# Dealing the convolution's filler products to the units of differential attention by their length

## What was changed

The weights of the units in the filler's schedule become nine less the number of key tiles. A unit of the 16 meta rows now gets 24 filler matmuls; row blocks 0 to 7 get 21, 18, 15, 12, 9, 6, 3 and 0. The sum stays 432 a layer, 216 for each pair. In the first pair, chunks now end after 24, 48, ..., 216 matmuls of a running count that stands, at the ends of units 0 to 15, at 24, 48, 69, 90, 108, 126, 141, 156, 168, 180, 189, 198, 204, 210, 213, 216. In the second pair the same shares come in the opposite order, and the count over units 20 to 35 goes 3, 6, 12, 18, 27, 36, 48, 60, 75, 90, 108, 126, 147, 168, 192, 216. The third tap moves from two steps behind the chunk to one, so that all three stand in one step of VectorE.

```diff
@@ -566,7 +566,7 @@
             SB_CHUNKS = CONV_SB * CHUNK_N
             ALL_CHUNKS = CONV_W_TILES * CHUNK_N
             SB_FILL = filler_ends([1] * (S + 2), SB_CHUNKS, 3 * KD)
-            DF_FILL = filler_ends([1] * U, ALL_CHUNKS - SB_CHUNKS, 3 * KD)
+            DF_FILL = filler_ends([TILES - len(key_tiles(i)) for _, i, _ in UNITS], ALL_CHUNKS - SB_CHUNKS, 3 * KD)
 
             def rows_of(s):
                 return N_META if s["key"] == XT else P
@@ -1417,7 +1417,7 @@
                             maxima(u, 1)
                         if 0 <= u - 1 < U:
                             difference(u - 1)
-                        taps_due(DF_FILL, u, SB_CHUNKS, (1, 1, 2))
+                        taps_due(DF_FILL, u, SB_CHUNKS, (1, 1, 1))
```

## The computation

```python
proj = h @ w_in[l]                      # 1040 x 1024 by 1024 x 3072
# differential attention, for a block of 128 query rows and all keys up to it
s1 = q1 @ k1.T * scale; s2 = q2 @ k2.T * scale
a = softmax(mask(s1)) - lam * softmax(mask(s2))
out = rms_norm(a @ v, norm_g) * (1 - lam_init)
# gated convolution: cb, cc, ch are 3 x 512 columns of proj
u = cc * ch
conv = sum(conv_w[j] * shifted(u, j) for j in range(3))
y_conv = cb * conv
mix = concatenate([y_sb, y_diff, y_conv]) @ w_out[l]
```

## Where the time went without the edit

| | before |
|---|---|
| time, median of 3 | 2241.24 us (2240.94 to 2243.44) |
| profiled execution, its time | 2237.94 us |
| its span | 2235.9 us |
| PE busy | 1754.9 us, 78% |
| DVE busy | 1215.4 us, 54% |
| ACT busy | 835.6 us, 37% |
| POOL busy | 626.3 us, 28% |
| mean granted TensorE clock | 0.87 |
| differential stage of the first layer | about 390 to 610 us of the span |

### One profiled run, no edit

One profiled execution on the slowest core, in us unless ns is written; L12 is line 12 of the kernel. 1 busy time (PEld: TensorE's weight loads), 2 busy tenths in 40 slices (PEclk: granted clock), 3 DMA queues, 4 the chain that ended last, 5 costly groups with the idle time before them and its releaser, 6 DMA issues. The chain is left out here.

```text
span 2235.9 us, 34433 instructions
## 1 busy us (share of the span) xinstructions
PE 1754.9 (78%) x10508; PEld 1510.5 (68%) x10509; DVE 1215.4 (54%) x2340; ACT 835.6 (37%) x1818; POOL 626.3 (28%) x796
## 2 busy tenths in 40 slices
PE   4999999989888927873259999999897898288812
PEld 3888888868767726762157888878786776277711
DVE  2234766655543366874921556657355432767758
ACT  2214776444321014651111266755344111256501
POOL 2232111211411104442741501013124111134355
PEclk7999999988979858997579999999698888599965
DMA  7651161201041138864646510121012210588564
GB/s 231 197 197 60 39 218 43 82 29 57 11 151 57 47 105 275 289 233 170 215 136 205 174 39 33 74 86 39 29 58 87 94 57 38 164 268 275 204 217 168
DMA packets 181422, 287.77 MB, mean 129 GB/s; under 512 B 13920, under 2 KB 128608, under 8 KB 181104
## 3 DMA queue, kind: packets, MB, share of 16 engines
q1 hardware_dynamic: 152400, 181.00, 24.7%
q10 hardware_dynamic: 16208, 58.86, 7.0%
q0 software_dynamic: 12672, 46.14, 6.2%
HBM read 205.55 MB, written 91.95 MB: 133 GB/s over the span
## 5 line engine op out<-in xcount | busy, mean ns | idle before, releaser
L848 PE MATMUL ps<-act_hi,cw_lo 128*128 128x346 f32 (+1 forms) x576 | 197.1, 342 | 0.0
L854 PE MATMUL ps<-act_hi,cw_hi 128*128 128x346 f32 (+1 forms) x576 | 190.2, 330 | 0.0
L851 PE MATMUL ps<-act_lo,cw_hi 128*128 128x346 f32 (+1 forms) x576 | 189.9, 330 | 0.0
L2161 PE MATMUL ps<-cst,nrm 128*128 128x128 f32 x144 | 35.4, 427 | 165.3 <-POOL nrm L2136 165.3
L238 PE MATMUL ps<-act_hi,w_lo 128*128 128x346 f32 (+1 forms) x384 | 127.6, 332 | 41.0 <-POOL w_lo L728 37.4
L1378 DVE TENSOR_REDUCE df_stat<-ps 16x1 f32<-16x16 f32 (+8 forms) x144 | 100.8, 700 | 87.3 <-PE ps L967 87.0
L1218 DVE TENSOR_TENSOR cw_lo<-c_raw,cw_hi 128x1024 fp32r<-128x1024 f32 x24 | 44.2, 1843 | 186.6 <-ACT cw_hi L1067 186.6
L2161 PEld LDWEIGHTS ps<-cst,nrm 128*128 128x128 f32 x144 | 28.2, 223 | 172.4 <-issue 172.4
L238 PE MATMUL ps<-wo_hi,mix_lo 128*128 128x512 f32 x288 | 128.6, 447 | 17.5 <-DVE wo_lo L609 15.5
L1159 ACT ACTIVATE prob<-ps,df_stat 16x16 f32<-16x16 f32 (+8 forms) x144 | 100.2, 697 | 100.5 <-DVE df_stat L1382 100.3
L246 PE MATMUL ps<-qk 64*128 64x512 f32 (+15 forms) x1080 | 132.8, 355 | 3.9 <-issue 3.0
(11 more groups left out here) (261 smaller groups left out, 4890.6 us busy)
## 6 DMA issues: line engine op xcount, KB each, us to landing
y_slots<-y_out ACTq DMA_DIRECT2D x52, 512.0 KB, 3.4
res<-h_rows SPq DMA_DIRECT2D x36, 512.0 KB, 5.5
e_raw<-in_w_gate_dram SPq DMA_DIRECT2D x32, 512.0 KB
e_raw<-in_w_up_dram SPq DMA_DIRECT2D x32, 512.0 KB
e_raw<-in_w_down_dram SPq DMA_DIRECT2D x32, 512.0 KB, 6.0
h_rows<-nrm ACTq DMA_DIRECT2D x28, 512.0 KB, 2.6
w_raw<-in_w_in_dram SPq DMA_DIRECT2D x24, 512.0 KB, 6.1
c_raw<-in_w_in_dram SPq DMA_DIRECT2D x24, 512.0 KB, 4.4
```

The source lines that it names most:

```text
L848: pe.matmul(ps[:, bank, 0:c1 - c0], cw_lo[c % 2][:, k, :], act_hi[:, k, c0:c1], start=k == 0, stop=False)
L851: pe.matmul(ps[:, bank, 0:c1 - c0], cw_hi[c % 2][:, k, :], act_lo[:, k, c0:c1], start=False, stop=False)
L854: last = pe.matmul(ps[:, bank, 0:c1 - c0], cw_hi[c % 2][:, k, :], act_hi[:, k, c0:c1], start=False, stop=k == KD - 1)
L2161: last = pe.transpose(ps[:, 2 * r + j, k * P:(k + 1) * P], nrm[r][:, kk * P:(kk + 1) * P], C["ident"])
```

## Forecast, written ahead of the run

TensorE was taken to bound the short units. Per layer, net dealing about +7 us, waits 16 and taps 2 made 25 together; 50 for both, cut to 44 for overlap: 2285 us, range 2262 to 2304.

## On the chip

New time over old: 1.0733, so slower.

| | before | after |
|---|---|---|
| time, median | 2241.89 us (4 runs) | 2405.85 us (4 runs, 2402.64 to 2407.73) |
| ratio, 95% interval | | 1.0733 (1.0712 to 1.0753) |
| profiled execution, its span | 2235.9 us | 2404.2 us |
| mean granted TensorE clock | 0.87 | 0.82 |
| differential stage, layer 1 / layer 2 | 209.9 / 213.6 us | 293.1 / 296.9 us |

The kernel is 164 us slower. The stage grew by 83.3 us in each layer, 166.6 us together, out of the 168.3 us between the two profiled spans. So nearly the whole loss lies in it.

A forecast was written before the change was run, and what follows sets the result against it.

The forecast's parts named there:

- The waits are about 16 us a layer: Chunks ending inside units: next chunk's first matmul waits for VectorE or ScalarE; about 2.5 us in block 2, 16 a layer.
- 72 matmuls out of blocks 4 to 6 save about 12 us, 48 out of block 7 nothing: Long units, per layer: 72 fewer matmuls worth 11.2 us, counted as 12; 48 fewer in block 7, where filler is free.
- 120 matmuls into short units cost 18.7 us a layer: Short units, which TensorE bounds: 120 added filler matmuls cost 18.7 us a layer.
- The taps in one step cost 2 us: All taps in one VectorE step hold the next take back by 2 us more.
- Some of it should overlap: Of the 50 us summed for both layers, part should overlap, so the loss was taken as 44 us.
- Faster if the takes come early enough to stall nothing, about 2236 us: Long units follow TensorE fully, low-clock ones saving double, takes stall nothing: about 2236 us; faster by over 0.2%, chance 0.06.

## Looking back

### Why the prediction was wrong

It said 2285 us (2262 to 2304), 44 us slower. The direction was right and its main mechanism, the wait for the single PSUM bank inside units, was real; the size was off by almost four times, because the sum had no term for the clock that TensorE loses behind a pause.

- **The main cause.** Chunks of the filler that end inside a unit make TensorE wait for VectorE or ScalarE. That costs the wait and, behind it, stretches at half clock. With the same dealing by length rounded so that chunks end with units, the kernel took 2305.68 us against 2405.85, some 100 of the 164 us less. Only 35 us of that are waits in front of filler (37.0 against 2.0 us); the busy time for the same matmuls fell by 75 us, and another wait of TensorE, in front of its transposes, grew by 10. The even dealing of before, merely shifted by half a unit's share, took 2465.48 us, so chunk ends inside units can do this without any thin unit. How much of the 100 us is theirs is shown in part: 43 us lie in the short units. In units 12, 13, 22 and 23 the rounding also raised the filler from six matmuls to nine. The 19 us in units 10 to 15 and the 34 us in units 20 to 25 can be owed to that too.
- **"The waits are about 16 us a layer": near.** The profile shows 37.0 us for both layers, 18.5 us each. The single waits were also near what the rows gave: 2.78 us where about 2.5 was forecast for block 2, up to 3.30 us where 3.4 was.
- **The step that failed: a pause was priced at its own length.** The sum counted the waits with the single PSUM bank as 16 us a layer and nothing behind them. After 3.30 us of waiting in unit 11 the granted clock was 0.50, and matmuls started 0.29 us apart instead of 0.156. It stayed at 0.50 until unit 26, 169 us, through units 20 to 25 where TensorE was busy 59.32 of 61.05 us. The rows of before held a warning: behind the idle 3.17 us in block 7 the product with the values took 3.84 us, in a stretch with a clock of 0.75, and the prediction itself spoke of a low clock behind block 7. The Trainium skill, page "TensorE: Matmul & The Clock Gate", section "HAM oscillation — how this bites in real kernels", describes a kernel whose wait for a DMA transfer in every tile of the contraction throws the array back to half rate each time. The trace of the shifted dealing, where the wait is for VectorE or ScalarE, agrees in part: a wait of 3.37 us, 0.29 us between matmuls for 11 us, fast again, and then the next wait, of 4.81 us; but behind that one the clock was 0.50 for 80 us.
- **"72 matmuls out of blocks 4 to 6 save about 12 us, 48 out of block 7 nothing": wrong in sign.** With chunks that end with units, where hardly any wait is left in front of filler, units 10 to 15 and 20 to 25 of the first layer took 44.5 and 44.2 us against 37.8 and 40.1 before, and block 7 took 60.6 against 53.9. Taking wide filler out of the long units so cost 17.6 us in the first layer, and 11.2 in the second (44.5, 58.4 and 43.8 us against 37.8, 57.9 and 39.7). The clock in the first layer was 0.71, 0.50 and 0.74 there, against 1.00, 0.75 and 0.96. Filling those units up with useless products, chunks still ending with units, brought 38.2, 52.5 and 40.7 us at 1.00, 0.77 and 1.00 in the first layer, but 54.4 us for units 20 to 25 in the second. So the filler in block 7 cost TensorE no time of its own, but it was not idle ballast: TensorE's longest pause there is 3.2 us with it and 5.1 without, and the clock over block 7 of the first layer was 0.75 with it and 0.50 without.
- **"120 matmuls into short units cost 18.7 us a layer": right.** With chunks that end with units, the short units (0 to 9 and 26 to 34) of the first layer took 19.3 us more, 49.0 and 48.4 against 37.9 and 40.2, with the taps in it.
- **"The taps in one step cost 2 us": small, and too high if anything.** In the same kernel the two steps of the first layer that hold all three taps, units 8 and 33, took 6.97 and 5.90 us, against 4.56 and 3.41 before; 12 more filler matmuls explain 1.9 of each, which leaves 0.5 and 0.6.
- **"Some of it should overlap", which took 50 down to 44:** no run shows any overlap. Where TensorE bounds a stage, a pause in it was paid in full and then again in clock.
- **"Faster if the takes come early enough to stall nothing, about 2236 us":** with the waits in front of filler down to 2.0 us, the kernel still took 2305.68 us, as the long units lost clock instead of saving.

What stays open: why the clock, once low, sometimes stays low under full work. With chunk ends inside units, useless products in the long units left it at 0.57 in units 10 to 15 of the first layer, but in the second it came back within unit 12; the kernel took 2417.58 us. With chunks that end with units and the same products it held 1.00 outside block 7 in one layer, and in the other stayed at 0.50 for 27 us with TensorE busy throughout. With the even dealing shifted by half a unit's share it stayed at 0.50 through a unit with twelve wide filler matmuls and TensorE busy for 13.26 of 13.32 us. With chunks that end with units it was back after the nine wide ones of unit 22. The rows do not tell these cases apart.

### What to carry to other kernels

When filler work is dealt out between dependent steps, deal it in units of its own hand-over: a chunk that ends in the middle of a step waits for a consumer that is only due in the next one. Price a pause of TensorE of some 3 us by what follows it at half clock, not by its length, and look for the granted clock in every window. Filler in a step that waits for other engines may look like ballast; before removing it, check what the clock does in that step.

### What the runs showed of the hardware that was not expected

- A clock of 0.50 persisted under nearly full load: TensorE was busy 59.32 of 61.05 us (562.86 to 623.91 us after the change) and 27.26 of 27.26 us (second layer, chunks that end with units, with useless products) without a rise. The work there was mostly narrow: scores on 32 rows, transposes, 64 columns of values. But with the even dealing shifted by half a unit's share it persisted through a unit with twelve wide filler matmuls too, busy 13.26 of 13.32 us (496.47 to 509.79 us).
- The clock also fell without a long pause: in the kernel whose chunks end with units at about 443.4 us, 1.7 us behind an idle time of 0.54 us and ahead of the three filler matmuls of unit 11; the unit before had nine. With useless products added to these units, they held 1.00.
- Equal work came out in more than one way: the kernel with chunks that end with units and useless products spread over 19 us (2292.79 to 2311.69), and its two layers took 40.7 and 54.4 us for the same units 20 to 25.
